# Hybrid mLSTM and attention encoder layer: gates and rotation inside the projection, the memory product as a stage of its own, written-out loops

**Profiler page.** One profiled execution on the slowest core, in us unless ns is written; L12 is line 12 of the kernel. 1 busy time (PEld: TensorE's weight loads), 2 busy tenths in 40 slices (PEclk: granted clock), 3 DMA queues, 4 the chain that ended last, 5 costly groups with the idle time before them and its releaser, 6 DMA issues. The chain is left out here.

```text
span 2828.9 us, 31968 instructions
## 1 busy us (share of the span) xinstructions
PE 2482.5 (88%) x11236; PEld 1999.2 (71%) x11236; DVE 1286.5 (45%) x1882; ACT 884.5 (31%) x1564; POOL 1064.5 (38%) x771
## 2 busy tenths in 40 slices
PE   6999999999999999994577776499599888968998
PEld 5888888888888888883455454378477776756887
DVE  6111111112111111103799997489489787862332
ACT  4111111111111111112344332334488776862121
POOL 4111111112211111100567564355377666756320
PEclk9999999999999999997798988699799999998999
DMA  4322222222222222110434332488622323115332
GB/s 157 119 75 75 74 89 75 75 75 89 75 100 78 89 75 75 53 60 20 143 113 151 102 112 89 163 282 281 203 81 81 113 73 97 35 43 204 109 141 90
DMA packets 182207, 299.33 MB, mean 106 GB/s; under 512 B 14864, under 2 KB 72720, under 8 KB 182080
## 3 DMA queue, kind: packets, MB, share of 16 engines
q1 hardware_dynamic: 145520, 225.29, 24.0%
q10 hardware_dynamic: 36560, 72.45, 7.0%
HBM read 190.41 MB, written 107.25 MB: 105 GB/s over the span
## 5 line engine op out<-in xcount | busy, mean ns | idle before, releaser
L148 DVE CAST a_w_hi<-a_raw 128x512 fp32r<-128x512 f32 (+1 forms) x152 | 170.8, 1194 | 995.1 <-PE a_acc L165 995.1
L154 POOL TENSOR_TENSOR a_w_lo<-a_raw,a_w_hi 128x512 fp32r<-128x512 f32 (+1 forms) x160 | 219.6, 1406 | 983.0 <-DVE a_w_hi L148 983.0
L163 PE MATMUL a_acc<-a_act_hi,a_w_hi 128*128 128x512 f32 x1368 | 533.1, 390 | 0.0
L164 PE MATMUL a_acc<-a_act_lo,a_w_hi 128*128 128x512 f32 x1368 | 532.7, 389 | 0.0
L165 PE MATMUL a_acc<-a_act_hi,a_w_lo 128*128 128x512 f32 x1368 | 532.7, 389 | 0.0
L202 ACT ACTIVATE a_stage<-a_acc 128x512 f32<-128x512 f32 x228 | 136.2, 598 | 1081.3 <-PE a_acc L165 1081.3
L1500 POOL TENSOR_TENSOR t_prob<-t_prob,t_rsum 128x1024 f32<-128x1024 f32 (+1 forms) x192 | 308.2, 1609 | 134.8 <-DVE t_rsum L1520 134.8
L164 PEld LDWEIGHTS a_acc<-a_act_lo,a_w_hi 128*128 128x128 f32 x1368 | 257.2, 188 | 53.4
L165 PEld LDWEIGHTS a_acc<-a_act_hi,a_w_lo 128*128 128x128 f32 x1368 | 257.1, 188 | 53.4
L163 PEld LDWEIGHTS a_acc<-a_act_hi,a_w_hi 128*128 128x128 f32 x1368 | 257.3, 188 | 53.1
L1579 PE MATMUL t_scr<-t_k,t_q 128*128 128x512 f32 x640 | 185.0, 404 | 43.8 <-DMA t_k<-stacks 23.8
(11 more groups left out here) (179 smaller groups left out, 4102.8 us busy)
## 6 DMA issues: line engine op xcount, KB each, us to landing
p_feat<-a_stage ACTq DMA_DIRECT2D x42, 1024.0 KB, 4.2
a_raw<-w_in SPq DMA_DIRECT2D x19, 2048.0 KB, 7.7
stacks<-r_flat SPq DMA_DIRECT2D x12, 1536.0 KB, 7.3
p_tok<-a_stage ACTq DMA_DIRECT2D x15, 1024.0 KB, 4.2
m_raw_kq<-p_feat SPq DMA_DIRECT2D x24, 512.0 KB, 5.4
t_q<-stacks SPq DMA_DIRECT2D x8, 1536.0 KB, 6.4
t_k<-stacks SPq DMA_DIRECT2D x16, 768.0 KB, 8.5
r_x<-p_tok SPq DMA_DIRECT2D x12, 768.0 KB, 4.9
```

The costliest lines, as they stand in the source:

```text
L148: nc.vector.tensor_copy(g.w_hi[:, slot, k, 0:width], g.raw[:, k, 0:width]).then_inc(g.hi_split[slot], 1)
L154: nc.gpsimd.tensor_sub(g.w_lo[:, slot, k, 0:width], g.raw[:, k, 0:width], g.w_hi[:, slot, k, 0:width].bitcast(F32)).then_inc(g.lo_split[sl ...
L163: nc.tensor.matmul(out, stat_hi(k), mov_hi(k), start=(k == 0), stop=False)
L164: nc.tensor.matmul(out, stat_hi(k), mov_lo(k), start=False, stop=False)
```

**Old kernel.**

| what | value |
|---|---|
| time, median of 3 runs | 2833.51 us (2833.12 to 2834.71) |
| profiled execution: span | 2828.9 us, 31968 instructions |
| profiled execution: its time, span and what lies around it | 2833.5 us |
| TensorE busy | 2482.5 us (88%) |
| VectorE busy | 1286.5 us (45%) |
| ScalarE busy | 884.5 us (31%) |
| GpSimd busy | 1064.5 us (38%) |
| project, to the last emptying | 1304 us |
| from there to the first matmul of mlstm | 53 us |
| mlstm | 416 us |
| rotate | 235 us |
| attend | 552 us |
| finish | 269 us |

**Task.**

```python
h = _rmsnorm(x, norm_pre)
p = h @ w_in                       # 1024 -> q_m k_m v_m o_m z_m if_raw q_a k_a v_a z_a g_m g_a
h_f = _mlstm_dir(qm, km, vm, ig[0], lf[0])
h_b = flip(_mlstm_dir(flip(qm), flip(km), flip(vm), flip(ig[1]), flip(lf[1])))
y_m = (h_mem * sigmoid(o_m) * silu(z_m)) @ w_mo
qa = _rope_2d(_head_rms(q_a.reshape(B, S, 16, 64), q_gain), rows, cols)
ka = _rope_2d(_head_rms(k_a.reshape(B, S, 4, 64), k_gain), rows, cols)
# attention over 16 query heads and 4 key heads of width 64, softmax over the sequence
y_a = (att * silu(z_a)) @ w_ao
merged = sigmoid(g_m) * y_m + sigmoid(g_a) * y_a
y = _rmsnorm(x + merged @ w_out, norm_final)
```

**Modification.**

`project` takes over the work of `prepare_gates` and of the rotation. It starts with the two units of memory values, tokens as the stationary side, one group per tile of tokens as it arrives; each tile's transposes stand before its group. Then come the gates' three groups and 34 *feature units* of 256 columns, six groups each. Eight units are queries and keys of the memory, five hold the attention's queries and keys (`turn`), one its values (`flip`), the rest the gate paths. During the first feature units VectorE and ScalarE work the gates out on chip (`gate chain`), and the gates are transposed by TensorE (`flip gates`). In the turn units a bank holds two heads channel-major. Each of the 30 banks goes through: square, two copies that swap the halves for the sine's part (ScalarE), a matmul in plain float32 with a pattern of ones (`same_head`, L779) that leaves each head's sum of squares in every one of its rows, root (ScalarE), reciprocal, cosine, sine and scaling (VectorE), addition (GpSimd), high half (ScalarE), low half (VectorE), and eight short stores a bank (16 in the key unit). No transposes are needed for them. High halves of the weights are made by ScalarE, and SyncE issues the stores.

`rotate` becomes `merge_memory`, the 24 groups of the memory product on six banks with nothing between them; GpSimd makes all the low halves and VectorE empties the banks with the gate. `over_turns` no longer writes a loop; each turn of `mlstm` and `attend` is written out. `finish` is as it was.

```diff
-def over_turns(eng, steps, step, count, ticks):
...
-
-    def ticks_of(i):
-        for _, late, kind, n in order:
-            turn = i - int(late)
-            if not isinstance(turn, int) or 0 <= turn < count:
-                step(kind, n, turn)
-
-    start = max(last, 1)
-    for i in range(first, start):
-        ticks_of(i)
-    with eng.Fori(start, count + first) as i:
-        ticks_of(i)
-    for i in range(count + first, count + last):
-        ticks_of(i)
-
...
+def over_turns(steps, step, count, ticks):
+
+    order = sorted((t + turn * ticks, kind, n, turn) for t, kind, n in steps for turn in range(count))
+    for _, kind, n, turn in order:
+        step(kind, n, turn)
...
+            if t >= 3:
+                put("sp", t - 3.4, "load x", t)
+            put("act", t - 2.5, "square", t)
+            put("dve", t - 2.3, "mean", t)
+            put("act", t - 2.0, "root", t)
+            put("dve", t - 1.9, "normalise", t)
+            put("pe", t - 1.5, "transpose", t)
+            put("act", t - 0.8, "high", t)
+            put("dve", t - 0.6, "low", t)
+        for k in range(KT):
+            put("act", (-1.95, -1.85, -1.45, -1.35, -0.75, -0.7, -0.65, -0.6)[k], "w high", (0, k))
+            put("pool", -1.0, "w low", (0, k))
+            put("act", 8.0 + 0.4 * k, "w high", (1, k))
+            put("pool", 8.3 + 0.4 * k, "w low", (1, k))
...
+        for f in range(NF):
+            first = group_of(f, 0, 0)
+            put("sp", first - 11.5 if f > 1 else (11.5, 13.5)[f], "load w", 5 + f)
+            for i in range(PIECES):
+                tick = first - 5.6 + 0.9 * i if f else 14 + 0.5 * i
+                put("act", tick, "f high", (f, i))
+                put("pool", tick + 0.3, "f low", (f, i))
+        for g in range(GROUPS):
+            put("pe", g, "group", g)
+        for n, (g, g2) in enumerate(pairs):
+            put("act", g + 1.0, "empty", (n, 0))
+            put("act", g2 + 1.0, "empty", (n, 1))
+            put("sp", g2 + 1.3, "store", n)
...
+        put("dve", FIRST_F + 1, "gate chain", 0)
...
+        put("pe", FIRST_F + 9.9, "flip gates", 0)
+        put("dve", FIRST_F + 11, "gate columns", 0)
+        put("sp", FIRST_F + 11.5, "store columns", 0)
...
+        for r, (g, _, _, _) in enumerate(turns):
+            for engine, late, kind in (
+                    ("act", 1.0, "square turn"), ("act", 1.05, "swap"), ("dve", 1.2, "cosine"), ("dve", 1.3, "sine"),
+                    ("pool", 1.5, "add"), ("pe", 1.9, "mean turn"), ("act", 2.1, "root turn"), ("dve", 2.25, "invert"),
+                    ("dve", 2.4, "scale"), ("act", 2.7, "turn high"), ("dve", 2.85, "turn low"),
+                    ("sp", 3.1, "store turn")):
+                put(engine, g + late, kind, r)
+        for v, (g, _, _) in enumerate(flips):
+            for engine, late, kind in (("act", 1.0, "v out"), ("pe", 1.9, "v flip"), ("act", 2.2, "v high"),
+                                       ("dve", 2.4, "v low"), ("sp", 2.8, "v store")):
+                put(engine, g + late, kind, v)
...
+                    elif kind == "square turn":
...
+                        act.wait_ge(acc_full, g + 1)
...
+                        if n >= 2:
+                            act.wait_ge(summed, n - 1)
+                        nc.scalar.activation(squares[n % 2][:], acc[g % NB][:], ACT.Square).then_inc(sq_made, 1)
...
+                    elif kind == "swap":
...
+                        nc.scalar.activation(swapped[n % 2][0:DA, :], acc[g % NB][DA:P, :], ACT.Copy)
+                        nc.scalar.activation(swapped[n % 2][DA:P, :], acc[g % NB][0:DA, :], ACT.Copy)\
+                            .then_inc(evacuated[g % NB], 1)
+                    elif kind == "root turn":
...
+                        nc.scalar.activation(roots[n % 2][:], flip[n % 2][:], ACT.Sqrt, scale=1.0 / DA, bias=eps[:])\
+                            .then_inc(rooted, 1)
+                    elif kind == "turn high":
...
+                        act.wait_ge(scaled, n + 1)
+                        if n >= 2:
+                            act.wait_ge(t_stored[n % 2], t_stored_by(n - 2))
+                        nc.scalar.activation(turn_hi[n % 2][:].bitcast(F32R), rotated[n % 2][:], ACT.Copy)\
+                            .then_inc(t_hi_made, 1)
...
+                    elif kind == "cosine":
...
+                        dve.wait_ge(evacuated[g % NB], g // NB + 1)
+                        if n >= 2:
+                            dve.wait_ge(t_lo_made, n - 1)
...
+                        nc.vector.scalar_tensor_tensor(out=rotated[n % 2][:], in0=acc[g % NB][:],
+                                                       scalar=gcol[:, kind_col:kind_col + 1],
+                                                       in1=tabs[:, 0, c * CH:(c + 1) * CH], op0=ALU.mult, op1=ALU.mult)\
+                            .then_inc(cosined, 1)
+                    elif kind == "sine":
+                        g, u, c, _ = turns[n]
+                        dve.wait_ge(evacuated[g % NB], g // NB + 1)
+                        kind_col = 3 if u == QK_UNITS - 1 else 1
+                        nc.vector.scalar_tensor_tensor(out=swapped[n % 2][:], in0=swapped[n % 2][:],
+                                                       scalar=gcol[:, kind_col:kind_col + 1],
+                                                       in1=tabs[:, 1, c * CH:(c + 1) * CH], op0=ALU.mult, op1=ALU.mult)\
+                            .then_inc(sined, 1)
+                    elif kind == "invert":
+                        dve.wait_ge(rooted, n + 1)
+                        nc.vector.reciprocal(roots[n % 2][:], roots[n % 2][:]).then_inc(inverted, 1)
+                    elif kind == "scale":
+                        dve.wait_ge(inverted, n + 1)
+                        dve.wait_ge(added, n + 1)
+                        nc.vector.tensor_mul(rotated[n % 2][:], rotated[n % 2][:], roots[n % 2][:]).then_inc(scaled, 1)
...
+                    elif kind == "turn low":
+                        dve.wait_ge(t_hi_made, n + 1)
+                        nc.vector.tensor_sub(turn_lo[n % 2][:], rotated[n % 2][:], turn_hi[n % 2][:]).then_inc(t_lo_made, 1)
...
+                    elif kind == "mean turn":
+                        pe.wait_ge(sq_made, n + 1)
...
+                            pe.wait_ge(rooted, n - 1)
+                        nc.tensor.matmul(flip[n % 2][:], same_head[:], squares[n % 2][:], start=True, stop=True)\
+                            .then_inc(summed, 1)
...
-def prepare_gates(nc, gate_rows, b_if, neg_max, floor, a_cols):
...
-def rotate(nc, p_tok, rope, q_gain, k_gain, stacks, v_stacks, p_feat, g_mem, w_mo, part):
...
+def merge_memory(nc, p_feat, g_mem, w_mo, part):
...
+                for m, (c, slot, j) in enumerate(groups):
+                    dve.wait_ge(gate_loaded[slot], 16 * (c + 1))
+                    dve.wait_ge(acc_full, m + 1)
+                    nc.vector.tensor_mul(stage[:, slot, j, :], stage[:, slot, j, :], acc[m % NB][:])\
+                        .then_inc(evacuated[m % NB], 1)
 
...
+                for m, (c, slot, j) in enumerate(groups):
+                    if m >= NB:
+                        pe.wait_ge(evacuated[m % NB], m // NB)
+
+                    def before_k(k):
+                        if slot == 0 and j == 0:
+                            pe.wait_ge(piece_lo, number["a", c, k // 2] + 1)
+                        if c == 0 and j == 0:
+                            pe.wait_ge(piece_lo, number["w", slot, k // 2] + 1)
+
+                    o = slice(j * P, (j + 1) * P)
+                    product(nc, pe, acc[m % NB][:], lambda k: w_hi[:, slot, k, o], lambda k: w_lo[:, slot, k, o],
+                            lambda k: act_hi[c % 2][:, k, :], lambda k: act_lo[c % 2][:, k, :], before_k)\
+                        .then_inc(acc_full, 1)
...
-    project(nc, x, w_in, norm_pre, p_feat, p_tok, gate_rows)
-    prepare_gates(nc, gate_rows, b_if, neg_max, floor, a_cols)
+    project(nc, x, w_in, bias, norm_pre, gains, rope, p_feat, p_tok, neg_max, floor, a_cols, stacks, v_stacks)
     mlstm(nc, p_feat, p_tok, neg_max, floor, a_cols, scratch("inverse", NDIR * CH), g_mem)
-    rotate(nc, p_tok, rope, q_gain, k_gain, stacks, v_stacks, p_feat, g_mem, w_mo, part)
+    merge_memory(nc, p_feat, g_mem, w_mo, part)
```

More of the change, by code:

```diff
@@ L387, in _ @@
+                for kind, n in steps("dve"):
+                    step(kind, n)
             @block.tensor
             def _(pe):
[L389 to L396 removed]
@@ L556 @@
+                pe.wait_ge(ident_made, 2)
+                for kind, n in steps("pe"):
+                    step(kind, n)
 CHUNKS = [(0, 8, 0), (0, 8, 4), (8, 4, 8)]
@@ L986, in _ @@
                 pe.wait_ge(ones_made, CREDIT + 1)
-                over_turns(pe, plan["pe"], step, HM, TICKS)
-QK = HA + KVA
-NST = HA + 2 * KVA
-def rotation_plan():
-    plan = {e: [] for e in ("sp", "pool", "act", "dve", "pe")}
-    for j in range(BLK):
-        for engine, tick, kind in (
```

(17 more changed lines are left out.)

1208 lines of the change are left out of this document (595 added, 613 removed).

**Effect.** Run time went down by 3.1%.

The changed kernel takes 2744.76 us (median of 4 runs, 2743.56 to 2745.83) against 2833.86 (4 runs), a ratio of 0.9685 with a 95% interval of 0.9671 to 0.9698: 89 us less. The prediction said 2764, with a range of 2722 to 2810. The other 2 us lie in what the times have beyond their spans (4.6 us before by the prediction's sum, 1.8 now), and what they are is not known.

A forecast was written before the change was run, and what follows sets the result against it. Limits differ by stage: TensorE's matmuls alone bound the projection, VectorE the memory stage, no engine the rotation. Terms -24 + 8 + 57 + 5 - 35 - 61 - 19 = -69 took 2833.5 to 2764 us, range 2722 to 2810.

The forecast's parts named there:

- The turn units, +57: Projection: 30 groups of queries and keys at a 7.5 us cycle through ScalarE and VectorE, not 5.44, costing 57 us more.
- the allowance of 0.3: Turn units: up to 0.35 us more for GpSimd's addition beside the scaling; 0.3 taken, making the cycle 7.5 us.
- Rival (b): Turn units: GpSimd's work stretches the reciprocal to 4.5 us, cycle 8.8 or 9, +96 us, total 2803; chance 0.20.
- rival (a): Turn units: reciprocal under 1.9 us, so TensorE's 6.4 us sets the pace, +24 us, total 2731; chance 0.15.
- Rival (d): Turn units: TensorE's waits drop its clock to 1.2 GHz, cycle 12.8 us, +159 us, total 2923; chance 0.09.
- The start, -24: Start of the projection: first four groups done by 45 us instead of 69.1, saving 24 us.
- The gate stage, -35: Between projection and memory stage: with gate preparation gone, TensorE's 53.0 us gap becomes 18 us, saving 35 us.
- The memory product, -61: Rotation gone: first high half to the attention's first load takes 160 us instead of 221.2, saving 61 us.
- The terms I had at nothing: Forecast 0: memory stage's first matmul to last store, from there to the memory product's first high half, and the finish.
- No wait stands at the loop's turn: Memory stage: four heads take equal time, VectorE is the bound, so writing them out changes 0 us.
- The attention, -19: Attention's four turns written out: two loop seams, with ScalarE waiting 9.96 and 9.51 us for issue, vanish, saving 19 us.
- written-out loops give nothing: Written-out loops: the seams' 19 us come back as waits for code, total 2783; chance 0.08.

**Why the prediction was right, and where its sizes were off.**

**The turn units, +57**: right, by its mechanism and nearly by its size. The cycle is 7.64 us and not 7.5. The steps that I added up came to 7.2, and the 0.43 that they lack is not where I put the allowance of 0.3. From start to start the reciprocal holds the chain 3.27 us in place of 3.0 (it takes 3.35), and the two copies 1.23 in place of 0.98, since each takes 0.59 at 64 partitions as well; the other steps are 0.1 less together. From the two narrow rows I had 5.6 ns an element; 128x512 gives (3.353 - 0.164)/511 = 6.2. A straight line through 1 and 20 elements was too short a base for 512. GpSimd's addition starts 0.2 us behind the scaling (514.84), for which I allowed up to 0.35, and cost nothing there (L701 took 0.69); it runs on beside the low half (L704, 0.98 in the median), which is off the chain. The Trainium skill ("VectorE: DVE Perf Modes", First, the fixed hardware budget) gives 4.3 us as an estimate, if each of its eight steps takes a cycle for every element; the trace shows 3.35. With and without the reciprocal, and with the chain broken elsewhere, the pace moved as the chain says. The stores I had mis-sized too: 0.26 us for a short one, from one row, where they stand 0.47 apart. Eight are 3.6 us, below the cycle; 16 in the key unit are 7.8 and not 4.2. That this cost nothing here is luck: the chain took nearly as long.

**Rival (b), a reciprocal held up by GpSimd**: refuted. All 30 take the same, those beside GpSimd's low halves too:

```profile
L697 DVE RECIPROCAL a_roots<-a_roots x30: 3353/3353/3355, 449.6 to 669.9; 128x512 f32<-128x512 f32 x30
```

**TensorE's pace in rival (a), 6.4**: right as well, 6.35 in two kernels. I put less trust in it when the trace of after seemed to show 0.6 for the head sum; the prediction's row of before (0.94) was the better measure.

**Rival (d), the clock**: refuted. TensorE waits 1.03 us before each head sum and is idle 25 of 216 us, and the granted clock stays 1.00, at its upper level of 2.4 GHz. Short waits of this length in a row did not lower it here. What the Trainium skill describes for another kernel with short idle times between groups ("TensorE: Matmul & The Clock Gate", A second HAM failure mode: psum-queue depth-cycling) did not come about in these units.

**The start, -24**: -28. GpSimd's first low half began at 7.9, not 10, and the eight ended at 20.6, so that the first group was emptied at 22.1 and not 25. The next three came 6.35 us apart, not 6.8.

**The gate stage, -35**: -37, by the same steps: 8.8 us to the first load and 7.4 to the first matmul.

**The memory product, -61**: -65. The step that failed is the pace of the pieces. I took the 2.9 us of before for the transfers' own; now they kept up with GpSimd's 2.32 us, and the low halves set the first group. Before, SyncE issued the rotation's own loads from 1780.76 on, beside them; that these had slowed the pieces is likely, but no run tests it alone.

**The terms I had at nothing** are about half of the 18 us that the sum lacks against the spans. Ahead of the memory product 6.3 us went: 3.8 of it are the barrier and the raised semaphores, which came back when I put them back, and most of the rest is the first piece, which lands in 3.8 us where it took 6.0. The memory stage became 3.9 us shorter. "No wait stands at the loop's turn" was wrong there: writing its heads out alone gave 2.6 of it. The remaining 1.3 is within what the stage differs by among the kernels that have it written out, 410.8 to 413.2 us.

**The attention, -19**: right to 0.3 us, partly by luck. I read the seams off the trace and they are what went. But their size was a property of the place of the code in the kernel before: forty more small copies there would have left 10 to gain. The rival "written-out loops give nothing" is refuted: no wait for issue of more than 3 us is left on ScalarE in that stage.

**What to carry to other kernels.**

When work is folded into the shadow of matmuls, add up the chain through the in-order engines once around, from an operation back to the same operation of the next item; the busy times of the engines (TensorE's, the highest, is 6.4 of 7.64 us) say nothing about it, and moving one operation behind the next item's first ones, for one more buffer, gave 35 us. Price an operation at its real width before trusting a rate from narrow rows, and count the issues of stores as work of an engine with its own bound. At every stage boundary count barriers and semaphores that are raised first, and look at a loop's seam in the trace as a cost of its own.

**What the hardware showed unexpectedly.**

The seam of this hardware loop costs 4 to 10 us of waiting for issue on ScalarE, and its size depends on where the loop's code lies: 9.96 and 9.51 us before, 5.5 and 4.9 after forty more small instructions, 5.2 and 4.3 after ninety. A kernel with more instructions was 9 us faster for that. That these waits are the engine's code being loaded again is a guess. The packets of the queues marked "instruction" speak little for it: with the attention's loop written out they fell from 60 to 46 on q14 but rose from 67 to 77 on q8, and with the forty and ninety copies, where the seams halved, they are 61 and 67. What is loaded, if anything, and why the place matters was not separated. And a 128x512 reciprocal takes 3.35 us, five times a product of the same size (0.68).
